# A second set of gate buffers with the taps inside the recurrence, and prompt attention two heads at a time

### What does this kernel compute?

```
h = RMSNorm(x);  z = h @ w_in  ->  xr, gr, q, k, v, iq, ik, iw, ga, gb
xc = causal 4-tap conv of xr                                # per channel
r, i = sigmoid(block-diagonal matmuls of xc + bias)          # 16 blocks of 64
a = exp(8 r log_sigmoid(lam));  u = sqrt(1 - a^2) * (i * xc)
hs[t] = a[t] * hs[t-1] + u[t]                                # scan over positions
branch_a = (hs * gelu(gr)) @ w_rnn_out
score = indexer(iq, ik, iw), top-128 of the causal keys per query
p = softmax(q.k / 8 + bias[relative bucket], selected keys)  # 8 heads of 64
branch_b = (p @ v) @ w_att_out
x += (sigmoid(ga) * branch_a + sigmoid(gb) * branch_b) @ w_o;  x += SwiGLU;  x += gated p @ w_ple
```

### Which lines change?

The buffers `rq`, `ig`, `sq` are doubled, and the GeLU gate is written into the output buffer. On DVE the taps of chunk c + 1 move into the recurrence of c, ahead of its last product; the small copies of states move to ACT (`initial_states`, `final_states`); the gather of the sample attention's output moves from chunk 5 to behind the last chunk, on all engines. In the attention a step s now has head 2(s // 8) + s % 2 and block s // 2 % 4, so that neighbouring steps are two heads of one block. Both products stand next to each other between the halves of a unit, with the values of the pair two before ahead of them, the two heads' matmuls alternating; the second step's turn stands at the unit's end.

```diff
+PAIRS = STEPS // 2
+def head_of(s):
+    return 2 * (s // (2 * TT)) + s % 2
+def block_of(s):
+    return s // 2 % TT
...
-    rq = place("rq", [P, EO], F32, "x", line * 4)
-    ig = place("ig", [P, EO], F32, "x", line * 5)
-    sq = place("sq", [P, EO], F32, "x", line * 6)
+    rq = [place("rq0", [P, EO], F32, "x", line * 4), place("rq1", [P, EO], F32, "act_lo", 22016)]
+    ig = [place("ig0", [P, EO], F32, "x", line * 5), place("ig1", [P, EO], F32, "ikw", 1184)]
+    sq = [place("sq0", [P, EO], F32, "x", line * 6), place("sq1", [P, EO], F32, "tail", 2304)]
...
-                    sp.wait_ge(tm_ok, TT * (h - 1))
+                    sp.wait_ge(tm_ok, 2 * TT * (h // 2))
...
             def gates(c):
-                if c >= 1:
-                    act.wait_ge(hs_ok, c)
-                else:
+                s = c % 2
+                if c >= 2:
+                    act.wait_ge(hs_ok, c - 1)
+                elif c == 0:
                     act.wait_ge(lru_v, 1)
                     job_read(act, ("vout", TT))
-                for g, dst in ((0, rq), (1, ig)):
+                else:
+                    act.wait_ge(sp_ok, 2)
+                for g, dst in ((0, rq[s]), (1, ig[s])):
...
+                    act.wait_ge(y_hi, c - 1)
+                    act.wait_ge(y_lo, c - 1)
+                read_tile(sc.activation(two(hmul[c % 2][:]), acc(t), ACT.Gelu_apprx_tanh), t)
             def lru_root(c):
                 act.wait_ge(q_lru, c + 1)
-                if c >= 1:
-                    act.wait_ge(hs_ok, c)
-                root(sq[:], rq[:], sqrt_ok)
+                root(sq[c % 2][:], rq[c % 2][:], sqrt_ok)
...
+            def initial_states(c):
+                act.wait_ge(decay_ok, c + 1)
+                sc.copy(seqs(rq[c % 2][:, SEQ:EO])[:, :, CW - 2:CW - 1],
+                        prmT[:, c, R_SH:NR].rearrange("p (b i) -> p b i", i=1)).then_inc(h0_ok, 1)
+            def final_states(c):
+                act.wait_ge(hs_ok, c + 1)
+                sc.copy(stO[:, c, C_CP:C_CS], xe[c % 2][:, SEQ:S0])
+                sc.copy(stO[:, c, C_CS:C_HP].rearrange("p (b i) -> p b i", b=NB),
+                        seqs(xe[c % 2][:, S0:EXT])[:, :, NJ:ST])
+                sc.copy(stO[:, c, C_HP:C_HS], hs[:, SEQ - 1:SEQ])
+                sc.copy(stO[:, c, C_HS:NC].rearrange("p (b i) -> p b i", i=1),
+                        seqs(hs[:, SEQ:EO])[:, :, ST - 1:ST]).then_inc(st_ok, 1)
...
             for c in range(DC):
+                if c >= 1:
+                    final_states(c - 1)
                 gates(c)
                 if c == 0:
                     sample_turned()
-                if c == SO_CHUNK:
-                    sample_out_hi()
                 lru_root(c)
+                if c >= 1:
+                    y_upper(c - 1)
                 if c + 1 < DC:
                     conv_line(c + 1, NTH[("xr", c + 1, False)])
                     round_weights(n + RING)
                     n += 1
-                if c >= 1:
-                    y_upper(c - 1)
+                initial_states(c)
                 gelu_path(c, NTH[("gr", c, False)])
                 round_weights(n + RING)
                 n += 1
+            final_states(DC - 1)
+            sample_out_hi()
             y_upper(DC - 1)
...
                 s = c % 2
+                q, u, w = rq[s], ig[s], sq[s]
                 dve.wait_ge(q_lru, c + 1)
                 if c:
                     dve.wait_ge(yt_ok, c)
-                link(v.tensor_scalar(hs[:], rq[:], 1.0, None, ALU.add))
+                    dve.wait_ge(st_ok, c)
+                link(v.tensor_scalar(hs[:], q[:], 1.0, None, ALU.add))
                 link(v.reciprocal(hs[:], hs[:]))
-
-                v.tensor_copy(stO[:, c, C_CP:C_CS], xe[s][:, SEQ:S0])
-                v.tensor_copy(stO[:, c, C_CS:C_HP].rearrange("p (b i) -> p b i", b=NB),
-                              seqs(xe[s][:, S0:EXT])[:, :, NJ:ST])
                 dve.wait_ge(sqrt_ok, c + 1)
-                link(v.tensor_tensor(sq[:], sq[:], hs[:], ALU.mult))
-                v.tensor_scalar(rq[:], hs[:], 2.0, -1.0, ALU.mult, ALU.add)
+                link(v.tensor_scalar(q[:], hs[:], 2.0, -1.0, ALU.mult, ALU.add))
+                v.memset(seqs(q[:, SEQ:EO])[:, :, 0:CW - 2], 0.0).then_inc(decay_ok, 1)
+                v.tensor_tensor(w[:], w[:], hs[:], ALU.mult).then_inc(u_w, 1)
                 job_read(dve, ("gate", c, 1, 0))
                 job_read(dve, ("gate", c, 1, 1))
-                link(v.scalar_tensor_tensor(ig[:], ig[:], 1.0, xc[s][:], ALU.add, ALU.mult))
-                link(v.tensor_tensor(ig[:], ig[:], sq[:], ALU.mult))
-
-                link(v.memset(seqs(rq[:, SEQ:EO])[:, :, 0:CW - 1], 0.0))
-                link(v.memset(seqs(ig[:, SEQ:EO])[:, :, 0:CW - 2], 0.0))
-                ins = v.tensor_copy(seqs(ig[:, SEQ:EO])[:, :, CW - 2:CW - 1],
-                                    prmT[:, c, R_SH:NR].rearrange("p (b i) -> p b i", i=1))
-                ins.then_inc(u_ok, 1)
+                link(v.scalar_tensor_tensor(u[:], u[:], 1.0, xc[s][:], ALU.add, ALU.mult))
+                if c + 1 < DC:
+                    conv_taps(c + 1)
+                dve.wait_ge(u_w, c + 1)
+                link(v.tensor_tensor(u[:], u[:], w[:], ALU.mult))
+                link(v.memset(seqs(u[:, SEQ:EO])[:, :, 0:CW - 1], 0.0))
+                v.memset(seqs(u[:, SEQ:EO])[:, :, CW - 3:CW - 2], 1.0).then_inc(u_ok, 1)
                 dve.wait_ge(u_ok, c + 1)
-                v.tensor_tensor_scan(hs[:], rq[:], ig[:], 0.0, ALU.mult, ALU.add).then_inc(hs_ok, 1)
+                dve.wait_ge(h0_ok, c + 1)
+                v.tensor_tensor_scan(hs[:], q[:], u[:], 0.0, ALU.mult, ALU.add).then_inc(hs_ok, 1)
                 dve.wait_ge(hs_ok, c + 1)
...
             for c in range(DC):
                 recurrence(c)
-                if c == SO_CHUNK:
-                    sample_out_lo()
-                if c + 1 < DC:
-                    conv_taps(c + 1)
                 branch(c)
-                if c == SO_CHUNK - 1:
+                if c == OWN_CHUNK:
                     sample_own()
+            sample_out_lo()
...
-                if c == SO_CHUNK:
-                    sample_gather()
                 if 2 * c - 1 < NB:
                     past_values(2 * c - 1)
                 if c + 1 < DC:
@@ -1960,15 +1979,17 @@
                 if 2 * c < NB:
                     past_values(2 * c)
+            sample_gather()
...
-            def attend_values(s):
-                h, i = s // TT, s % TT
-                pe.wait_ge(pT_ok, s + 1)
-                if s == 0:
+            def attend_values(p):
+                i = block_of(2 * p)
+                pe.wait_ge(pT_ok, 2 * p + 2)
+                if p == 0:
                     job_read(pe, ("smask", 1))
-                elif s % (2 * TT) == 0:
-                    pe.wait_ge(o_lo, s // (2 * TT))
+                elif p % TT == 0:
+                    pe.wait_ge(o_lo, p // TT)
                 for k in range(i + 1):
-                    ins = te.matmul(psX[3][head_rows(h), P * i:P * (i + 1)], vtok[:, k, HD * h:HD * (h + 1)],
-                                    pT[s % 2][:, k, :], start=(k == 0), stop=(k == i),
-                                    tile_position=(0, HD * (h % 2)))
+                    for b in range(2):
+                        h = head_of(2 * p + b)
+                        ins = te.matmul(psX[3][head_rows(h), P * i:P * (i + 1)], vtok[:, k, HD * h:HD * (h + 1)],
+                                        pT[b][:, k, :], start=(k == 0), stop=(k == i),
+                                        tile_position=(0, HD * b))
                 ins.then_inc(pv_done, 1)
...
+            def attend_mid(u):
+                if u >= 2:
+                    attend_values(u - 2)
+                if u < PAIRS:
+                    attend_products(2 * u)
+                    attend_products(2 * u + 1)
+                if u >= 1:
+                    attend_turn(2 * u - 2)
             for n in range(U["ga"], U["gb"]):
-                s = 2 * (n - U["ga"])
-                run_around(n, lambda: attend(s))
-                attend(s + 1)
+                u = n - U["ga"]
+                run_around(n, lambda: attend_mid(u))
+                if u >= 1:
+                    attend_turn(2 * u - 1)
...
-            run_around(U["gb"], lambda: attend(STEPS))
-            attend(STEPS + 1)
-            attend(STEPS + 2)
+            run_around(U["gb"], lambda: attend_mid(PAIRS))
+            attend_turn(STEPS - 1)
+            attend_values(PAIRS - 1)
```

More of the change, by code:

```diff
@@ L114 @@
 STEPS = NH * TT
-SO_CHUNK = 5
+PAIRS = STEPS // 2
[3 more added lines that the diff above has]
+    return s // 2 % TT
+OWN_CHUNK = 6
 OROW_CHUNK = 5
@@ L132, in plan_aux @@
             jobs += ["spt", "spn"]
-        if c == SO_CHUNK:
-            jobs.append("so")
+    jobs.append("so")
     for s in range(STEPS):
@@ L251, in hybrid_decoder_step @@
     xc = [place(f"xc{i}", [P, EO], F32, "x", line * (2 + i)) for i in range(2)]
```

(39 more changed lines are left out.)

31 lines of the change are left out of this document (9 added, 22 removed).

### What did one profiled run look like?

One profiled execution on the slowest core, in us unless ns is written; L12 is line 12 of the kernel. 1 busy time (PEld: TensorE's weight loads), 2 busy tenths in 40 slices (PEclk: granted clock), 3 DMA queues, 4 the chain that ended last, 5 costly groups with the idle time before them and its releaser, 6 DMA issues.

```text
span 1142.1 us, 19136 instructions
## 1 busy us (share of the span) xinstructions
PE 1072.7 (94%) x7847; PEld 992.8 (87%) x7847; DVE 475.8 (42%) x747; ACT 402.9 (35%) x650; POOL 424.9 (37%) x259
## 2 busy tenths in 40 slices
PE   4889999999877899999999989999999999999897
PEld 4877997777677788788999989999999999999896
DVE  2326897678877332322333332322210123121553
ACT  5324234455454433332333342222212222222543
POOL 2613531224224443333444254433334344344530
PEclk9989999999988999999999999999999999999899
DMA  6552174333212232212325232332234322222402
GB/s 176 166 107 74 54 216 122 108 99 107 60 38 56 74 79 57 65 28 59 104 81 166 79 107 78 92 92 69 70 91 121 94 74 85 59 81 72 129 1 79
DMA packets 168748, 101.96 MB, mean 89 GB/s; under 512 B 12626, under 2 KB 160754, under 8 KB 168418
## 3 DMA queue, kind: packets, MB, share of 16 engines
q1 hardware_dynamic: 168674, 100.91, 31.3%
HBM read 93.26 MB, written 7.63 MB: 88 GB/s over the span
## 4 chain that ended last, share of the span: by engine, by line
PE 81%; DVE 10%; ACT 4%; DMA 2%; issue 2%; POOL 1%; SPq 0%; DVEq 0%; ACTq 0%; POOLq 0%
PE psD L1702 69%; PE psX L1967 2%; PE held L1989 2%; DVE xc L1103 2%; PE psX L1657 2%; DVE hs L1252 1%; DVE ig L1248 1%; DMA wraw<-in_w_in 1%; PE psX L1898 1%; PE held L1657 1%; DVE stO L1255 1%; PE held L1855 1%; PE psX L1785 1%; ACT L605 1%; DVE h_lo L1033 1%
## 5 line engine op out<-in xcount | busy, mean ns | idle before, releaser
L1488 POOL TENSOR_TENSOR wlo<-wraw,whi 128x1024 fp32r<-128x1024 f32 (+4 forms) x165 | 361.1, 2191 | 651.4 <-ACT whi L596 651.4
L1702 PE MATMUL psD<-h_hi,whi 128*128 128x272 f32 (+1 forms) x1616 | 349.0, 298 | 13.5 <-DVE h_lo L1033 9.1
L1702 PE MATMUL psD<-h_lo,whi 128*128 128x272 f32 (+1 forms) x1616 | 338.4, 291 | 0.0
L1702 PE MATMUL psD<-h_hi,wlo 128*128 128x272 f32 (+1 forms) x1616 | 336.8, 290 | 0.0
L1702 PEld LDWEIGHTS psD<-h_hi,whi 128*128 128x128 f32 (+1 forms) x1616 | 256.8, 191 | 36.9 <-issue 25.4
L1702 PEld LDWEIGHTS psD<-h_lo,whi 128*128 128x128 f32 (+1 forms) x1616 | 258.3, 191 | 0.0
L1702 PEld LDWEIGHTS psD<-h_hi,wlo 128*128 128x128 f32 (+1 forms) x1616 | 257.0, 191 | 0.0
L596 ACT CAST whi<-wraw 128x1024 fp32r<-128x1024 f32 (+4 forms) x165 | 155.0, 940 | 283.0 <-PE psD L1702 257.3
L1702 PE MATMUL psD<-act_hi,whi 128*128 128x272 f32 x672 | 142.1, 293 | 0.0
L1702 PE MATMUL psD<-act_lo,whi 128*128 128x272 f32 x672 | 139.5, 289 | 0.0
L1702 PE MATMUL psD<-act_hi,wlo 128*128 128x272 f32 x672 | 138.7, 288 | 0.0
(11 more groups left out here) (261 smaller groups left out, 1009.5 us busy)
## 6 DMA issues: line engine op xcount, KB each, us to landing
wraw<-in_w_in SPq DMA_DIRECT2D x48, 512.0 KB, 4.5
wraw<-in_w_ffn_gate SPq DMA_DIRECT2D x22, 512.0 KB, 3.8
wraw<-in_w_ffn_up SPq DMA_DIRECT2D x22, 512.0 KB, 3.8
wraw<-in_w_ffn_down SPq DMA_DIRECT2D x16, 384.0 KB, 3.4
wraw<-in_w_ffn_down SPq DMA_DIRECT2D x16, 320.0 KB, 3.2
kpg<-in_cache_k SPq DMA_DIRECT2D x16, 256.0 KB, 3.0
kpg<-in_cache_v SPq DMA_DIRECT2D x16, 256.0 KB, 3.3
wraw<-in_w_rnn_out SPq DMA_DIRECT2D x8, 512.0 KB, 3.9
```

The costliest lines, as they stand in the source:

```text
L1488: g_.tensor_tensor(wlo[:, s, 0:rc, 0:cc], wraw[:, s, 0:rc, 0:cc], whi[:, s, 0:rc, 0:cc].bitcast(F32), ALU.subtract).then_inc(w_lo, 1)
L1702: ins = te.matmul(psD[0:cc, b0 + half, 0:HT], w[:, s, c, 0:cc], m[:, k0 + c, HT * half:HT * (half + 1)], start=(part == 0 and c == 0 and w ...
```

### How long did it take before?

| | us |
|---|---|
| median of 3 runs | 1145.45 (1144.55 to 1146.38) |
| the profiled execution | 1143.85 |
| its span, first to last instruction | 1142.1 |
| recurrence stage, about | 210 to 376 |
| prompt attention, about | 376 to 536 |

### What was expected?

PE's work bounds the attention; in the recurrence PE waits 22.4 us on DVE's taps. 1143.85 - 3.3 (recurrence) - 23.7 (attention) = 1116.9, median 1.6 higher: 1118 us; own range 1110 to 1124, wider 1100 to 1130.

### What happened to the run time?

Faster: a run takes 4.0% less time than it did.

The changed kernel takes 1099.89 us (median of 4 runs, 1098.42 to 1100.36) against 1145.0 us for the kernel before on the same chip: a ratio of 0.960, with a 95% interval of 0.9589 to 0.9612. The forecast was 1118. The profiled execution took 1099.85 us, its span 1098.1 (before 1143.85 and 1142.1).

A forecast was written before the change was run, and what follows sets the result against it.

The forecast's parts named there:

- All 6.1 us lie on the chain: Recurrence: GpSimd's three instructions exclude DVE's taps, last product and scan, adding 6.1 us to DVE's chain each round.
- a chain of 19.6 us as the bound of all six: Recurrence, gates of chunk 1 to 7: six rounds of 20.07 - 7.08 + 6.1 + 0.5 = 19.6 us.
- The second buffer set does not part the chunks: Recurrence: next chunk's tanh still stands behind the scan and four state copies on ACT, costing 0.5 us a round.
- The entry: Into the attention: PE waits some 5 us for the sample gather's PSUM bank; loss 2 us, between nothing and 6.
- DVE's last chunk is about 4 us shorter: End of the recurrence: DVE's shorter last chunk was the ground for counting a loss of only 2 us.
- the products: Attention: products of two heads on halves of the rows run together, so their time halves, saving 11.7 us.
- the values: Attention: values of two heads on halves of the columns run together, saving 10.5 us, between nothing and 11.0.
- sixteen fewer cuts into dense work: Attention: sixteen of 32 cuts into a dense unit for half-array work go away, saving 1.5 us, between nothing and 3.
- the freed recurrence: Rival, 0.15: GpSimd falls beside the reciprocal or DVE goes first; rounds 18.2 us, all 22.4 us of waits go, 1099.
- Values one after the other: Rival, 0.11: in the attention each pair's values take the time of two steps, the 10.5 us is lost, 1128.5.
- No turn in the attention's middle waits for DVE: Rival, 0.10: a turn comes late behind a rnn unit, one microsecond in each of eight units: 1126; whole tiles, 1137.
- the slow rival: Rival, 0.04: attention bias tiles load late at three switches and PE waits if GpSimd is not ahead; 1154 at 12 us.

The follow-up runs named there:

- the run with small tiles: Changed kernel with GpSimd lowering only 64 of 1024 columns of each weight tile lowered during the recurrence, part of the result left out: 1087.83 us (0.950).
- The recurrence alone: Kernel before with only the second gate buffer set, the moved taps and the late gather, the attention left old: 1123.72 us (0.982).
- the run with the turn last: Kernel before with only the order of an attention step changed to product, values, turn instead of product, turn, values: 1139.62 us (0.9959).
- the converse run: Changed kernel with the order between the halves of a unit changed from values, products, turn to products, turn, values: 1104.38 us (0.964).

### Why was the prediction wrong, step by step?

**The mechanism on DVE was right, its price not.** GpSimd's instructions do lie between the taps, the last product and the scan. But they cost 5.0 us a chunk (7.49 - 2.49), not 6.1. "All 6.1 us lie on the chain" counted each DVE instruction as shut out for good; a tap of 0.83 us holds GpSimd's next instruction up by only 0.5 (1.89 us for the branch beside the taps, 1.35 in the earlier trace rows), so a third of a us is saved at each of three changes. Without GpSimd the chain is 13.3 us (scan to scan 18.29, 280.92 to 299.21, less 5.0), and the forecast had 13.5. So the chain is 18.3 us there, not 19.6; from chunk 2 to chunk 6 the scans are 18.47, 18.30, 17.39 and 17.20 us apart. The Trainium skill, SBUF — State Buffer (SBUF: two separate sides), says that a DVE operation with two SBUF inputs and a GpSimd operation that reads SBUF exclude each other, and that whichever starts first keeps the ports "for the whole instruction". The rows agree on who is shut out (taps, products and scan with two inputs; not the reciprocal with one, 3.70 us beside a tile), and differ on how long (0.5 of 0.83 us). The number of inputs is not all of it: the copies of eight columns in the earlier trace rows have one, and were shut out too.

**The step that failed most is the round: a chain of 19.6 us as the bound of all six.** For the last two the forecast even added 3 us; it saw that PE has less other work there, but made a longer round of it. In the first three rounds PE's own 18.0 us is the bound, and the gates wait for nothing: the taps of chunks 2, 3 and 4 end 3.6, 2.3 and 1.9 us ahead of their gates, a lead that the chain of 18.3 uses up slowly. In the last three PE has 16.0, 13.9 and 13.9 us of its own work, as the run with small tiles shows, the past values being done with chunk 4. There the chain is the bound, at 18.73, 16.22 and 18.28 us (16.22 where part of GpSimd's time falls on the scan, behind the taps); before they were 20.07, 23.61 and 21.96, and the forecast had 61.8 in all against the 53.2 measured. The first three, 54.1 against 58.8, are the rest of the 13 us. The 3 us for the last two rounds were not worked out from rows. Chunk 0, 1.4 us, was not counted at all.

**The second buffer set does not part the chunks: right in the order.** Tanh does stand behind the scan and the four copies, which cost 0.4 us (in chunk 5, 319.76 to 320.18 on ACT; the forecast had 0.5). Taking it from there changed the time by nothing that the intervals show.

**The entry: the wait right, its cost not.** The wait was forecast at some 5 us and is 4.66, where it was forecast. But the loss is 6.5 us, not 2. "DVE's last chunk is about 4 us shorter" failed: from the gates of chunk 7 to the end of the maximum of step 1 on DVE it is 20.6 us (332.87 to 353.50), and was 21.3 (354.21 to 375.48). The branch of chunk 7 alone takes 2.65 us instead of 0.69, beside a tile of GpSimd:

```profile
347.97 2.70 POOL L1509 TENSOR_TENSOR wlo<-wraw,whi 128x1024 fp32r<-128x1024 f32 x1 [5.06 <-ACT whi L606]
...
348.57 2.65 DVE L1291 TENSOR_TENSOR hmul<-hs,hmul 128x512 f32<-128x512 f32 x1
```

And PE had a second wait, 2.08 us for the own values, and ran slowly behind each: some eight dense pairs at 0.45 us from one to the next instead of 0.25. The granted clock, third from the end in this row of the table of stages, was 0.79 there:

```profile
337.00:361.00 24.00, 17.27 (x102) 15.70 (x102) 15.93 (x24) 12.44 (x24) 8.31 (x6) 0.79 0.26 66
```

The recurrence alone, with the old order of products, loses 1.9 us. That this is near the forecast's 2 is luck: there half a unit covers the wait, and the pairs, for which the 2 was meant, took that cover away.

**The attention: the products right, the values at their bound, one term missing.** Two heads take 32.64 us instead of 40.36, so 7.72 less, and four times that for eight heads is 30.9 (30.0 from the third product on). Products bring 11.7, as forecast. Values bring 11.0, the bound of their term. Of the rest the order brings 6.0 us by the run with the turn last (the converse run puts half of the turns back, at 0.2 us each), and 2.1 is left over for sixteen fewer cuts into dense work (forecast 1.5, bounds 0 to 3); no run shows these alone. The order of turn and values had no term, though the earlier trace rows had the 0.37 us and the change moves the turn next to dense work. On the values the rule that the forecast set against them (the Trainium skill, TensorE: Matmul & The Clock Gate, Part 3) does not hold here: both heads use all rows, and a pair takes what one head took. In the pair that starts at 442.16 us a weight load runs from 442.33 to 442.47 beside a matmul from 442.32 to 442.60. The rule that bears on the missing term is another: the Trainium skill, TensorEngine Tiling (Array Packing), Key Properties, says that a change of the tiling mode drains TensorE. A turn uses the whole array, as dense work does, and values use halves of the columns; the rows agree in that a turn ahead of values costs 0.19 us more than one ahead of dense work. They do not part it from other causes: values take 0.37 us to the next whether dense work follows (444.06 to 444.43 before) or a turn (440.41 to 440.78 with the turn last), the first dense pair costs about the same behind values as behind a turn (0.35 and 0.34 us to the next), and no row has values without such a change on both sides. That the drain is the cause is argued, not shown.

**The rivals.** The time came out where the freed recurrence had put it, 1099, and one of its signs is there, rounds of 18.0 us without a wait up to chunk 4. But its reason is not: GpSimd's instructions do not fall beside the reciprocal, and taking them out brought another 12 us. By the table the recurrence and the entry gained 13.4 us, not 22.4; that the sum meets the rival's number is luck, since the attention brought 6.3 more than forecast. Values one after the other fell by their rows. No turn in the attention's middle waits for DVE. The bias tiles do come late, as the slow rival had it, and GpSimd is not a unit ahead there. GpSimd's waits for them, of which the kernel before has none:

```profile
POOL tm L1607 <- DMA th<-bias_lines: 10.3, 3, 3.6
```

At each of the three switches DVE then waits some 2.7 to 2.9 us for GpSimd's sum. PE has no wait there, so nothing of that rival's price was paid.

### What carries over to other kernels?

Work out for each round which engine bounds it there, not once for the loop: here PE's own work fell from 18.0 to 13.9 us in the last rounds, so that the same chain was hidden in the first and bare in the last. When a change reorders work on PE, price each neighbour (what stands ahead of what) from the start-to-next distances in the trace, and not only the instructions that come and go. And price two parts of a change together where they meet: the pairs took away the half unit that covered the new wait of the recurrence (1.48 us against 4.66).

### What was not expected of the hardware?

- A DVE instruction and a GpSimd product shut each other out for less than their durations: a tap of 0.83 us held GpSimd up by 0.5, and 6.1 us of GpSimd's instructions cost DVE 5.0.
- Matmuls on the two halves of the columns run beside each other even when the heads do not alternate, up to two blocks a head; from three on it costs 0.26 and 0.49 us.
